# Spacing the pairs of attention heads over the weight tiles: one pair to three tiles instead of two

### What is the reference?

```python
hproj = x @ w_in[l]
na_qkv, ml_q, ml_k, ml_v, ml_o, ml_gates, merge_g = jnp.split(hproj, IN_SPLIT_POINTS, axis=-1)
y_na = neighborhood_attention(na_qkv[:, :, 0], na_qkv[:, :, 1], na_qkv[:, :, 2], na_rpb[l])
y_ml = mlstm_branch(ml_q, ml_k, ml_v, ml_o, ml_gates, ...)
g_na, g_ml = jnp.split(jax.nn.sigmoid(merge_g), 2, axis=-1)
mixed = g_na * (y_na @ w_branch_na[l]) + g_ml * (y_ml @ w_branch_ml[l])
x = layer_norm(DEEPNORM_ALPHA * x + mixed @ w_out[l], ln1_g[l], ln1_b[l])
f = conv_glu(x, w_up, conv_w, conv_b, w_down)
x = layer_norm(DEEPNORM_ALPHA * x + f, ln2_g[l], ln2_b[l])
# inside neighborhood_attention, for each row of the grid:
sc = jnp.where(valid, sc + bias, NEG_BIG)
p = jax.nn.softmax(sc, axis=-1)
o = jnp.einsum('bhjqrk,bhrjkd->bhjqd', p, vb)
```

### Which lines change?

`NA_STEP` goes from 2 to 3. The same value is read by all three engines that take part, so the pairs begin behind tiles 41, 44, ... 62 in place of 41, 43, ... 55, and the last pair's values come behind tile 71 in place of 61. The operations themselves are the same.

```diff
-NA_AT, NA_STEP = T_MLO + 1, 2
+NA_AT, NA_STEP = T_MLO + 1, 3
```

### Where does the old version spend its time?

The page is one execution under the profiler, slowest core; times in us unless marked ns, Lnnn a source line. Parts: engine busy times, 40 slices in busy tenths (PEclk is TensorE's granted clock), DMA queues, the critical chain, the costliest instruction groups (busy, mean ns, idle before and its releaser), DMA issues.

```text
span 1007.2 us, 12474 instructions; the slowest of 8 cores (993.3 to 1007.2 us)
## 1 busy us (share of the span) xinstructions
PE 884.5 (88%) x4107; PEld 623.8 (62%) x4107; DVE 743.4 (74%) x699; ACT 617.7 (61%) x584; POOL 28.2 (3%) x57
## 2 busy tenths in 40 slices
PE   7999388899999898999999969999778789778787
PEld 5887266778786455679965645676545446445564
DVE  4553478666546678777799887999878878878887
ACT  4532456544335677666586656877766766766775
POOL 0300010000000001001000000000000000000000
PEclk9999798688888988999999988999889899999899
DMA  8931698274448987999699999999999999999992
GB/s 235 330 144 42 197 280 232 94 254 148 159 151 271 337 295 231 331 337 336 231 310 337 329 335 336 340 327 336 342 332 340 336 328 340 342 329 342 327 337 83
DMA packets 43502, 278.65 MB, mean 277 GB/s; under 512 B 5356, under 2 KB 5932, under 8 KB 12512
## 3 DMA queue, kind: packets, MB, share of 16 engines
q1 hardware_dynamic: 39600, 265.83, 79.1%
q0 software_dynamic: 3840, 12.03, 4.2%
HBM read 277.26 MB, written 0.54 MB: 276 GB/s over the span
## 4 chain that ended last, share of the span: by engine, by line
PE 48%; DMA 27%; DVE 9%; issue 8%; ACT 7%; ACTq 0%; DVEq 0%; POOL 0%; SPq 0%; POOLq 0%
PE ps L1187 47%; DMA raw<-w 27%; ACT whi L431 4%; DVE wlo L775 4%; PE ps L1190 1%; DVE glu L1051 0%; DVE smax L880 0%; DVE sc L878 0%; ACT L539 0%; ACT sc L539 0%; DVE q_cv L824 0%; DVE st L1058 0%; ACT L560 0%; ACT L556 0%; DVE side L1047 0%
## 5 line engine op out<-in xcount | busy, mean ns | idle before, releaser
L775 DVE TENSOR_TENSOR wlo<-raw,whi 128x2048 fp32r<-128x2048 f32 (+2 forms) x263 | 566.5, 2174 | 165.9 <-ACT whi L431 165.2
L431 ACT ACTIVATE whi<-raw 128x2048 fp32r<-128x2048 f32 (+2 forms) x263 | 474.6, 1820 | 180.6 <-DMA raw<-w 138.7
L1187 PE MATMUL ps<-whi,x_hi 128*80 128x512 f32 (+1 forms) x224 | 97.0, 433 | 4.6 <-ACT whi L431 4.6
L1187 PE MATMUL ps<-whi,x_lo 128*80 128x512 f32 (+1 forms) x224 | 95.0, 424 | 0.0
L1187 PE MATMUL ps<-whi,x1T_hi 128*80 128x512 f32 (+1 forms) x176 | 70.2, 399 | 3.0 <-DVE x1T_lo L775 2.1
L1187 PE MATMUL ps<-whi,x1T_lo 128*80 128x512 f32 (+1 forms) x176 | 69.7, 396 | 0.0
L1187 PE MATMUL ps<-wlo,x_hi 128*80 128x512 f32 (+1 forms) x224 | 64.0, 410 | 0.3 <-DVE wlo L775 0.3
L1187 PE MATMUL ps<-wlo,hT 128*64 128x512 f32 x172 | 48.4, 398 | 16.6 <-DVE wlo L775 16.6
L1187 PE MATMUL ps<-wlo,x_own 128*64 128x512 f32 (+1 forms) x176 | 52.0, 422 | 7.9 <-DVE wlo L775 7.9
L1187 PE MATMUL ps<-whi,x_own 128*128 128x512 f32 (+1 forms) x176 | 56.0, 446 | 0.0
L1187 PE MATMUL ps<-whi,hT 128*128 128x512 f32 (+1 forms) x200 | 55.5, 400 | 0.5 <-ACT whi L431 0.5
(11 more groups left out here) (248 smaller groups left out, 1325.5 us busy)
## 6 DMA issues: line engine op xcount, KB each, us to landing
raw<-w SPq DMA_DIRECT2D x239, 1024.0 KB, 19.9
raw<-w SPq DMA_DIRECT2D x8, 768.0 KB, 23.6
raw<-w SPq DMA_DIRECT2D x16, 256.0 KB, 12.7
x_tok<-xtok POOLq DMA_DIRECT2D x16, 256.0 KB, 8.7
xT_raw<-xT SPq DMA_DIRECT2D x2, 1024.0 KB, 17.2
xk_raw<-xkey POOLq DMA_DIRECT2D x4, 512.0 KB, 10.0
wml<-a_dram POOLq DMA_DIRECT2D x4, 320.0 KB, 10.8
bias<-bias POOLq DMA_DIRECT2D x8, 160.0 KB, 5.9
```

The lines of the kernel that those rows point to most:

```text
L431: copy = lambda o, i, **kw: nc.scalar.activation(o, i, ACT.Copy, **kw)
L775: return tt(o, i, high.bitcast(F32), ALU.subtract)
L1187: return nc.tensor.matmul(o, a, b, start=start, stop=stop, skip_group_check=True)
```

### How fast was the old version?

| | |
|---|---|
| time, median of 2 runs | 1006.38 us |
| profiled execution, its own time | 1008.75 us |
| its span on the slowest core (0) | 1007.2 us |
| PE busy | 884.5 us (88%) |
| DVE busy | 743.4 us (74%) |
| ACT busy | 617.7 us (61%) |
| low part of a weight tile, DVE | mean 2174 ns, x263 |
| high part of a weight tile, ACT | mean 1820 ns, x263 |
| moved by the transfers | 278.65 MB, mean 277 GB/s |

### What was expected?

The prediction took a ScalarE-VectorE chain to pace the pairs, with transfers losing perhaps 6 us instead of 11 and later stages shifting whole. It expected 4 us less: 1002.5 us, 8 times in 10 between 997 and 1008 us.

### Did it help?

The kernel now needs 0.56% less time.

With one pair to three tiles the kernel took 1001.93 us, the median of 43 runs, beside 1006.09 us for the kernel before in 42 runs. The ratio is 0.9944, with a 95% interval of 0.992 to 0.9968: 5.6 us less, between 3.2 and 8.0 us. It compares fast executions alone, without those in which the cores of one die ran long at a lower clock, so it is not the ratio of the two medians.

What follows compares the result with a forecast made beforehand.

Steps and rivals of the forecast that it cites:

- The bound at the change: Over the score pairs, a chain between ScalarE and VectorE sets the pace, not TensorE or weight transfers alone: 9.33 us a pair.
- The pace of a pair: With three tiles to a pair, 11.5 us or 3.83 us a tile; some 4.0 us a tile with more function changes.
- The lost transfers, paid at about 450 us: Weight transfers stalled early, 11 us in all, are paid before the next stage; the change cuts this to perhaps 6 us.
- the ring: The buffer of raw weight tiles: full during the pairs, so transfers queue; empty before the next stage, where a transfer ends the wait.
- Tile 65: Weight tile 65 was to come at about 404 us, where it came at about 407 us, leaving the ring full for less time.
- The stage behind: The stage after is computing-bound and begins that much earlier; the rest shifts whole.
- The way to the other side: Loads of x_tok wait for the last pair, ten tiles later; ScalarE stalls on them, making it 1010 us with function changes.

### Why the time came as predicted, and not by the transfers

**The main cause.** The change saves TensorE one wait that nothing hid, and the slow tile after it. In the kernel before, on core 0, TensorE stands 2.68 us before the values of the last pair but one, because ScalarE makes their copy only behind the last exponential, a change of function, a sigmoid and the high parts of two weight tiles. Another 0.56 us follow at the transposes, and then a whole tile of products at the lower clock; on the other cores the first wait is 1.49 to 2.69 us and the clock falls as far or less. From there on TensorE alone sets the pace, at 2.77 us a tile, and what it loses is never made up. With only these last steps moved two tiles later, at the old spacing of two tiles, the stage from the first scores to the first product of `x_tok` went from 133.4 to 129.5 us; the change brings it to 128.3 us. Behind the last scores alone it went from 68.1 to 64.6 us, all that the change gains there (3.6 us). With useless products in the wait and the clock held up by them, this part took 66.5 us: about 1.7 us of the loss are the lowered clock and 1.9 us the waits. The rest of the gain, 1.6 us, lies in the pairs themselves: a third tile in a round adds 17.8 / 7 = 2.5 us, where it takes TensorE 2.77 us outside. That the round has room for it because the loop of ScalarE and VectorE sets its length follows from the rows; no run takes this part by itself.

**The bound at the change: right.** The prediction said that neither TensorE nor the transfers pace the pairs, but a loop: scores on VectorE, exponential and a high part on ScalarE, a low part on VectorE, the next scores. With the exponential alone moved one tile later, behind the next high part and at the old spacing, seven pairs took 51.5 us in place of 65.3, and the kernel went to 0.988 of before (0.981 to 0.995).

**The pace of a pair: right.** It was forecast at 11.5 us, or up to 12 us with more changes of function; measured, 83.1 / 7 = 11.9 us. ScalarE has 588 instructions in place of 584, the four changes of function more that were counted from the order of the program; core 0 shows 11 in the pairs in place of 7, where the prediction had 12 in place of 8. Each is a row of 1.28 us, and the next activation starts 1.29 to 1.30 us after the start of that row. The Trainium skill's page "ScalarE: Activation LUTs", section "What ACT_TABLE_LOAD costs", gives about 1283 ns for the load, which this trace shows too, and a drain that makes a switch some 2.66 us; no such drain shows ahead of the loads here (in one round ScalarE's reading of the exponential's sum ends at 344.07 us and the load starts at 344.08 us), and the measured time decides.

**The lost transfers, paid at about 450 us: wrong.** This step carried the sum, and it fell. The prediction took 11 us in which the transfers stood for time that the stage pays back when the ring is empty. With each tile of the merge gates transferred by half, their share fell to 0.61, the stage stayed at 133.6 us, and the two stages behind it gained nothing. The misreading was of the chain of waits: its transfer of 17.77 us landed at 452.6 us, after the first product of `x_tok` at 448.4 us, and it released ScalarE, not TensorE, which the same trace shows busy in all of the 65 us from 390 to 455 us. The wait of TensorE that the chain meets next, 0.88 us at 456 us, is there after the change too, as long. That the transfers run on without a pause after the change, at 336 in place of 313 GB/s, goes with the gain and does not make it; most likely the tiles are used up more evenly. Here a pause of the transfers cost nothing, as the ring held what TensorE took next.

**Tile 65: mis-sized.** It was put at 407 us before and 404 us after on core 0; its low-part products began at 408.7 and 397.8 us. The early lead was larger than forecast, 14.0 us at tile 60, as the pairs weigh less on each tile, and most of it is given back up to tile 71, while the pairs still run and the kernel before is already through with them.

**The stage behind: right.** The products of `x_tok` take 48.6 us before and after, and the way to the feed-forward block 108.1 and 107.7 us. What was gained at their start stayed.

**The way to the other side: did not come.** The loads of `x_tok` begin at 421.3 us in place of 399.1 us on core 0, ScalarE takes the first at 432.5 us, and no wait for them is recorded.

So 4 us were forecast and 5.6 us measured (3.2 to 8.0), with the pace of the pairs right and the account of the gain wrong: of the 5.2 us in this stage 1.6 us come from the rounds and 3.6 us from a wait and a clock that the prediction did not speak of. That forecast and measurement lie so close is luck.

**A theory that fell on the way.** It looked as if the room between the steps of a pair made the whole gain. With pairs every three tiles but steps two tiles apart, TensorE waited 11.5 us for the copies, more than the 6.6 us before on the same core, and the stage was 128.9 us long. Waits inside the rounds are covered by the loop; only the one behind the last exponential was not. With pairs every three tiles and the values alone one tile earlier, such a wait of 2.42 us stood behind the last exponential again, and the stage was 130.7 us long.

### What carries over to other kernels?

Where two engines pass work back and forth in program order, first find the loop and the rows at which each waits for the other; moving one step of it behind the next independent work was worth more here than spreading the rounds: the exponential behind a high part took 12 us off this stage, of which 2.3 us were lost again in the next, and the wider spacing took off 5 us. Sort the waits of the engine that paces the next stage by place: those inside a loop that is slower anyway cost nothing here, the last one ahead of its own stage did cost. A pause of the transfers is no loss until a product waits for a weight, so look for that wait before counting the pause.

### What did the runs show of the hardware?

A wait can cost TensorE more than its length. Behind waits of 2.68 and 0.56 us on core 0 the products of one tile, of 512 columns each, started 0.43 us apart, the lower of its two levels, 1.2 GHz, and later ones 0.23 us apart. In the 8 us from the end of the longer wait the granted clock was 0.57 on this core, and 1.00 where useless products filled the wait; over the eight cores it lay between 0.57 and 0.87, and the part behind the last scores, 66.9 to 69.3 us, was the longer the lower it was. The Trainium skill's page "TensorE: Matmul & The Clock Gate", section "HAM oscillation — how this bites in real kernels", tells of waits for transfers after which each stretch of products starts at the lower clock; these rows agree, with waits for two other engines. Inside the rounds the lower clock cost nothing: before, seven pairs took 64.7 to 65.9 us on the four cores (4 to 7) with a mean granted clock of 0.80 over them, and 64.8 to 65.4 us on the four with 0.87 to 0.95, since the loop of the other two engines was slower than TensorE at either. Why cores 4 to 7 stood so low in that execution is not shown: over the pairs they had 1.00 after the change, so not all of the rise in the stage's mean clock, from 0.90 to almost 1.00, comes from the waits that went away.
